# Direct marking of the first expert's rows, a row-tiled combine, and expert weights loaded in pairs of ring slots

## The diff under test

Four things are changed together.

- Router: the two token tiles' steps are issued side by side without a wait between them, the rank matmuls run on float32r operands in three matmuls instead of five, and the first item's one-hot matrix is computed from the rank directly. The root of the second norm comes ahead of the copy of the logits, and `turned_rows(0)` comes before the item table is done.
- Combine: the down product keeps its four 512-column pieces on four groups of 32 partitions and sums over f in PSUM. The combine then multiplies 32 rows at a time, each group with its own PSUM bank. The second token tile's combine is done within the next item (after its slot 0), the last one at the end.
- Weights: a partition holds eight neighbouring rows of w_gate_up (32 KB) instead of four (16 KB). A pair of slots is filled by one 4 MB transfer, except the first loads. The columns of h are ordered to fit.
- Output: the first token tile is stored as one transfer of 1 MB, the second in four pieces.

```diff
@@ -110,9 +110,13 @@
...
     def __call__(self, ins):
+        self.go(ins)
+        self.eng.wait_ge(self.sem, self.n)
+    def go(self, ins):
         self.n += 1
         ins.then_inc(self.sem, 1)
-        self.eng.wait_ge(self.sem, self.n)
@@ -1438,19 +1447,24 @@
...
-            sp.dma_start(gfp[:].rearrange("p (q j) -> p q j", q=4), i_["norm_ffn"][0].rearrange("(q p j) -> p q j", q=4, j=4)).then_inc(S("router_in"), 16)
+            sp.dma_start(gfp[:].rearrange("p (q j) -> p q j", q=2), i_["norm_ffn"][0].rearrange("(q p j) -> p q j", q=2, j=8)).then_inc(S("router_in"), 16)
...
+        def weight_runs(e, pair):
+            if pair < 2:
+                return gexp_w[bass.ds(e, 1), pair * 1024:(pair + 1) * 1024, :].rearrange("e (p k) c -> p (e k c)", k=8)
+            return down_w[bass.ds(e, 1), :, :].rearrange("e (p k) c -> p (e k c)", k=4)
...
-            if s_ < 4:
-                src = gexp_w[bass.ds(e, 1), s_ * 512:(s_ + 1) * 512, :].rearrange("e (p k) c -> p (e k c)", k=4)
-                dst = RING[:, s_, :] if place is None else place[:]
-            else:
-                src = down_w[bass.ds(e, 1), :, :].rearrange("e (p k) c -> p (e k c)", k=4)[:, (s_ - 4) * 4096:(s_ - 3) * 4096]
-                dst = RING[:, s_, :]
-            sp.dma_start(dst, src).then_inc(S(loaded or f"expert{s_}"), 16)
+            src = weight_runs(e, s_ // 2)[:, s_ % 2 * 4096:(s_ % 2 + 1) * 4096]
+            dst = RING[:, s_, :] if place is None else place[:]
+            sp.dma_start(dst, src).then_inc(S(loaded or f"pair{s_ // 2}"), 16)
+        def expert_pair(e, pair):
+            dst = RING[:, 2 * pair:2 * pair + 2, :].rearrange("p s c -> p (s c)")
+            sp.dma_start(dst, weight_runs(e, pair)).then_inc(S(f"pair{pair}"), 16)
@@ -1494,26 +1508,28 @@
...
-            expert_slot(0, k_ % 3)
+            expert_slot(0, k_ % 3, None, "first_pair" if k_ % 3 < 2 else None)
...
-        def expert(e, n, slots_=range(6)):
-            for s_ in slots_:
-                if s_ < 2:
-                    sp.wait_ge(S(f"used{s_}"), n - 1)
-                elif s_ < 4:
-                    sp.wait_ge(S(f"used{s_}"), n)
+        def expert(e, n, pairs=range(3)):
+            for pair in pairs:
+                if pair == 0:
+                    sp.wait_ge(S("used1"), n - 1)
+                elif pair == 1:
+                    sp.wait_ge(S("used3"), n)
...
-                    sp.wait_ge(S("down_done"), n * 4)
-                expert_slot(e, s_)
-        expert(2, 2, (0, 1))
-        expert(1, 1, (2, 3, 4, 5))
-        expert(2, 2, (2, 3, 4, 5))
+                    sp.wait_ge(S("down_done"), n)
+                expert_pair(e, pair)
+        for s_ in range(2):
+            sp.wait_ge(S(f"used{s_}"), 1)
+            expert_slot(2, s_)
+        expert(1, 1, (1, 2))
+        expert(2, 2, (1, 2))
@@ -1523,10 +1539,13 @@
...
+        sp.wait_ge(S("summed"), (nov + NE) * 8)
+        sp.dma_start(ov[:, 0, :], x_sb[:, 0, :]).then_inc(S("out_done"), 16)
...
-            sp.wait_ge(S("summed"), (nov + NE) * 8 + (2 * c - 4))
-            sp.dma_start(ov[:, :, c * 512:(c + 1) * 512], x_sb[:, :, c * 512:(c + 1) * 512]).then_inc(S("out_done"), 16)
-        sp.wait_ge(S("out_done"), 64)
+            sp.wait_ge(S("summed"), (nov + NE) * 8 + c + 1)
+            sp.dma_start(ov[:, 1, c * 512:(c + 1) * 512], x_sb[:, 1, c * 512:(c + 1) * 512]).then_inc(S("out_done"), 16)
+        sp.wait_ge(S("out_done"), 80)
@@ -1559,7 +1578,7 @@
...
         for tt in range(TT):
-            act.activation(h2[:, tt, :].rearrange("p (c j q) -> p c j q", c=4, j=4), x_sb[:, tt, :].rearrange("p (c q j) -> p c j q", c=4, j=4),
+            act.activation(h2[:, tt, :].rearrange("p (c j q) -> p c j q", c=2, j=8), x_sb[:, tt, :].rearrange("p (c q j) -> p c j q", c=2, j=8),
                            ACT.Copy, scale=stat[:, 8 + tt:9 + tt]).then_inc(S("n2_x"), 1)
@@ -1574,9 +1593,8 @@
...
             act.activation(sgm[:], px[1][:, 256:512].rearrange("p (h c) -> p h c", h=2)[:, :, 0:64], ACT.Sigmoid).then_inc(S("sig_done"), 1)
-            for c in range(4):
-                act.wait_ge(S("down_done"), n * 4 + (c + 1))
-                act.activation(yt[:, c % 2, :], pj[1][:, c % 2 * 512:(c % 2 + 1) * 512], ACT.Copy).then_inc(S("y_ready"), 1)
+            act.wait_ge(S("down_done"), n + 1)
+            act.activation(yt[:], pj[0][:, 0:512], ACT.Copy).then_inc(S("y_ready"), 1)
@@ -1613,15 +1631,17 @@
...
         pe.wait_ge(S("r_onehot"), V("r_onehot") + 1)
-        pe.matmul(px[0][:, 0:NE], C("before"), e12[:, 0, :], start=True, stop=True)
-        pe.matmul(px[0][:, NE:2 * NE], C("ones"), e12[:, 0, :], start=True, stop=False)
-        pe.matmul(px[0][:, NE:2 * NE], C("before"), e12[:, 1, :], start=False, stop=True)
-        pe.matmul(px[0][:, 2 * NE:3 * NE], C("ones"), e12[:, 0, :], start=True, stop=False)
-        pe.matmul(px[0][:, 2 * NE:3 * NE], C("ones"), e12[:, 1, :], start=False, stop=True).then_inc(S("r_rank"), 1)
+        e01 = e12[:].rearrange("p a e -> p (a e)")
+        pe.matmul(px[2][:, 0:2 * NE], before_r[:], e01, start=True, stop=False, skip_group_check=True)
+        pe.matmul(px[2][:, NE:3 * NE].rearrange("p (a e) -> p a e", a=2), ones_r[:], over(e12[:, 0, :], 1, [P, 2, NE]),
+                  start=False, stop=False, skip_group_check=True)
+        pe.matmul(px[2][:, 2 * NE:3 * NE], ones_r[:], e12[:, 1, :], start=False, stop=True, skip_group_check=True).then_inc(S("r_rank"), 1)
...
             pe.wait_ge(S("n2_x"), 2)
+            if type(n) is not int or n > 1:
+                pe.wait_ge(S("y_ready"), n - 1)
             pe.wait_ge(S("oh_ready"), n + 1)
@@ -1636,25 +1656,27 @@
...
-        def combine(n, c):
-            pe.wait_ge(S("y_ready"), n * 4 + (c + 1))
-            for tt in range(TT):
-                pe.wait_ge(S("summed"), n * 8 + (2 * c + tt + 1))
-                pe.matmul(px[2 + tt][:], ohwt[:, tt * P:(tt + 1) * P], yt[:, c % 2, :], start=True, stop=True).then_inc(S("combined"), 1)
+        def combine(n, tt):
+            for c in range(4):
+                pe.wait_ge(S("summed"), n * 8 + (4 * tt + c + 1))
+                mm = pe.matmul(sums[c], ohwt[c * 32:(c + 1) * 32, tt * P:(tt + 1) * P], yt[c * 32:(c + 1) * 32, :], start=True, stop=True)
+            mm.then_inc(S("combined"), 1)
...
             for s_ in range(4):
-                w, loaded = RING[:, s_, :], f"expert{s_}"
+                w = RING[:, s_, :]
                 if peeled == 1 and s_ < 2:
-                    w, loaded = ahead[s_][:], f"ahead{s_}"
-                    pe.wait_ge(S(loaded), 16)
-                elif peeled == 0 or s_ >= 2:
-                    pe.wait_ge(S(loaded), (n + 1) * 16)
-                else:
-                    pe.wait_ge(S(loaded), n * 16)
+                    w = ahead[s_][:]
+                    pe.wait_ge(S(f"ahead{s_}"), 16)
+                elif s_ == 0 and peeled == 0:
+                    pe.wait_ge(S("first_pair"), 32)
+                elif s_ == 0:
+                    pe.wait_ge(S("pair0"), n * 16)
+                elif s_ == 2:
+                    pe.wait_ge(S("pair1"), (n + 2) * 16)
                 for j in range(4):
@@ -1663,6 +1685,9 @@
...
                     mm.then_inc(S(f"used{s_}"), 1)
+                if s_ == 0 and peeled != 0:
+                    combine(n - 1, 1)
             choose_rows(n + 1)
@@ -1674,24 +1699,26 @@
...
             pe.wait_ge(S("act_ready"), n + 1)
+            for f in range(4):
+                g, h = f // 2, f % 2
+                if f == 0:
+                    pe.wait_ge(S("pair2"), (n + 2) * 16)
+                for c in range(4):
+                    mm = pe.matmul(pj[0][c * 32:(c + 1) * 32, 0:512], act_t[:, h, g * 32:(g + 1) * 32],
+                                   RING[:, 4 + g, h * 2048 + c * 512:h * 2048 + (c + 1) * 512], start=f == 0, stop=f == 3)
+            mm.then_inc(S("down_done"), 1)
             pe.wait_ge(S("ohwt_ready"), n + 1)
-            for c in range(4):
-                for f in range(4):
-                    g, h = f // 2, f % 2
-                    if c == 0 and h == 0:
-                        pe.wait_ge(S(f"expert{4 + g}"), (n + 1) * 16)
-                    mm = pe.matmul(pj[1][f * 32:(f + 1) * 32, c % 2 * 512:(c % 2 + 1) * 512], act_t[:, h, g * 32:(g + 1) * 32],
-                                   RING[:, 4 + g, h * 2048 + c * 512:h * 2048 + (c + 1) * 512], start=True, stop=True)
-                mm.then_inc(S("down_done"), 1)
-                if c:
-                    combine(n, c - 1)
-            combine(n, 3)
+            pe.wait_ge(S("y_ready"), n + 1)
+            combine(n, 0)
         choose_rows(0)
...
         item_pe(1, 1)
-        item_loop(pe, item_pe, 2)
+        nov = item_loop(pe, item_pe, 2)
+        pe.wait_ge(S("xt_ready"), nov + (NE + 1))
+        for c in range(4):
+            mm = pe.matmul(last_sums[c], ohwt[c * 32:(c + 1) * 32, P:2 * P], yt[c * 32:(c + 1) * 32, :], start=True, stop=True)
+        mm.then_inc(S("combined"), 1)
```

(96 more changed lines are left out.)

## The program it belongs to

```python
x = x + hybrid_mixer(h, ...)            # three token mixers, gated, projected to 2048
h = rmsnorm(x, norm_ffn[l])
x = x + hierarchical_moe(h, ...)

def hierarchical_moe(h, w_grp, b_grp, w_exp, b_exp, w_gate_up, w_down):
    xt = h.reshape(N, D)                                   # N = 256, D = 2048
    grp_prob = softmax(xt @ w_grp + b_grp)                 # 4 groups, best one is taken
    grp_w, grp_idx = lax.top_k(grp_prob, 1)
    exp_logits = (xt @ w_exp + b_exp)[..., 8 experts of the chosen group]
    top_w, top_idx = lax.top_k(softmax(exp_logits), 2)
    weights = grp_w * top_w / sum(top_w)
    combine = zeros(N, 32).at[token, expert_id].add(weights)
    for each group of 8 of the 32 experts:
        gate, up = split(xt @ w_gate_up[e])                # w_gate_up: 32 x 2048 x 1024
        act = silu(gate) * up * combine[:, e]
        y = y + act @ w_down[e]                            # w_down: 32 x 512 x 2048
    return y
```

## The kernel as it stood

| | |
|---|---|
| median of 3 runs | 1742.28 us (1742.11 to 1743.79) |
| the profiled execution's own time | 1745.15 us |
| its span | 1743.3 us |
| PE matmul busy | 1563.6 us (90%) |
| DVE / ACT / POOL busy | 616.9 / 575.8 / 620.9 us |
| bytes moved by DMA | 549.59 MB in 110871 packets |
| w_gate_up: 126 transfers of 2048 KB | 21.9 us from issue to landing |
| w_down: 64 transfers of 2048 KB | 15.2 us from issue to landing |

### Its profile

One profiled execution on the slowest core, in us unless ns is written; L12 is line 12 of the kernel. 1 busy time (PEld: TensorE's weight loads), 2 busy tenths in 40 slices (PEclk: granted clock), 3 DMA queues, 4 the chain that ended last, 5 costly groups with the idle time before them and its releaser, 6 DMA issues.

```text
span 1743.3 us, 27301 instructions
## 1 busy us (share of the span) xinstructions
PE 1563.6 (90%) x10756; PEld 938.1 (54%) x10756; DVE 616.9 (35%) x1088; ACT 575.8 (33%) x945; POOL 620.9 (36%) x482
## 2 busy tenths in 40 slices
PE   6999999999999999994988888988888989898988
PEld 5998888888877878872333232323232323232322
DVE  2461333446666625014332222222232223232323
ACT  5552454454454456433221211121212121212111
POOL 4895887687888889960000000000000000000000
PEclk9999999999999999996999898989898989898989
DMA  7853454444454488954999999999999999999996
GB/s 273 234 207 132 168 183 170 157 169 145 154 196 169 135 274 327 335 188 172 401 429 427 429 429 429 428 427 430 429 428 427 430 429 428 427 430 429 428 428 279
DMA packets 110871, 549.59 MB, mean 315 GB/s; under 512 B 19620, under 2 KB 21976, under 8 KB 85592
## 3 DMA queue, kind: packets, MB, share of 16 engines
q1 hardware_dynamic: 110552, 548.69, 79.4%
q10 hardware_dynamic: 256, 0.03, 0.0%
HBM read 540.28 MB, written 8.39 MB: 315 GB/s over the span
## 4 chain that ended last, share of the span: by engine, by line
PE 56%; DMA 32%; DVE 5%; ACT 2%; issue 2%; SPq 1%; POOL 1%; ACTq 0%; DVEq 0%
DMA ring<-in_w_down 31%; PE pj L463 24%; PE pj L1684 10%; PE px L1644 8%; PE pj L470 7%; PE px L1166 1%; PE px L1661 1%; SPq L1453 1%; POOL wr L427 1%; DVE zb L1132 1%; DMA ring<-in_w_in 1%; PE px L959 1%; DVE st L1180 1%; DVE wbuf L1101 1%; PE px L889 1%
## 5 line engine op out<-in xcount | busy, mean ns | idle before, releaser
L427 POOL TENSOR_TENSOR wr<-ring,wr 128x512 fp32r<-128x512 f32 (+1 forms) x472 | 617.1, 1336 | 152.6 <-ACT wr L422 147.5
L463 PE MATMUL pj<-wr,hr 128*128 128x512 f32 x1920 | 453.3, 393 | 2.7 <-ACT wr L422 1.4
L463 PEld LDWEIGHTS pj<-wr,hr 128*128 128x128 f32 x1920 | 355.7, 188 | 80.5 <-issue 5.0
L422 ACT ACTIVATE wr<-ring 128x512 fp32r<-128x512 f32 (+1 forms) x480 | 285.4, 616 | 253.4 <-PE pj L463 160.7
L1684 PE MATMUL pj<-ring,act_t 128*32 128x512 f32 x1024 | 213.3, 766 | 104.3 <-DVE ohwt L1826 49.0
L1832 DVE TENSOR_TENSOR x_sb<-x_sb,px 128x512 f32<-128x512 f32 x256 | 176.1, 688 | 337.0 <-PE px L1644 337.0
L1644 PE MATMUL px<-yt,ohwt 128*128 128x512 f32 x512 | 261.9, 640 | 0.0
L1661 PE MATMUL px<-ring,xt 128*32 128x256 f32 x4032 | 242.6, 392 | 13.4 <-DMA ring<-in_w_gate_up 12.3
L1661 PEld LDWEIGHTS px<-ring,xt 128*32 128x32 f32 x4032 | 128.6, 109 | 134.8 <-DMA ring<-in_w_gate_up 25.5
L1579 ACT ACTIVATE yt<-pj 128x512 f32<-128x512 f32 x128 | 76.4, 597 | 362.8 <-PE pj L1684 362.8
L1644 PEld LDWEIGHTS px<-yt,ohwt 128*128 128x128 f32 x512 | 89.4, 200 | 195.1 <-issue 102.8
(11 more groups left out here) (326 smaller groups left out, 882.9 us busy)
## 6 DMA issues: line engine op xcount, KB each, us to landing
ring<-in_w_gate_up SPq DMA_DIRECT2D x126, 2048.0 KB, 21.9
ring<-in_w_down SPq DMA_DIRECT2D x64, 2048.0 KB, 15.2
ring<-in_w_in SPq DMA_DIRECT2D x44, 2048.0 KB, 8.0
ring<-in_w_out SPq DMA_DIRECT2D x8, 2048.0 KB, 10.6
ring<-in_w_branch SPq DMA_DIRECT2D x8, 1024.0 KB, 6.4
gsb<-gates_d SPq DMA_DIRECT2D x12, 512.0 KB, 7.0
ring<-in_w_branch SPq DMA_DIRECT2D x8, 512.0 KB, 6.7
ahead<-in_w_gate_up SPq DMA_DIRECT2D x2, 2048.0 KB, 7.9
```

The costliest lines, as they stand in the source:

```text
L422: act.activation(half(hi), src, ACT.Copy).then_inc(S("split_hi"), 1)
L427: e.tensor_tensor(half(lo), src, half(hi).bitcast(F32), ALU.subtract).then_inc(S(done), 1)
L463: mm = pe.matmul(bank[:, tt * 512:(tt + 1) * 512], a_(ah, tt), wu[wh], start=first and n == 0, stop=last and n == 2)
```

## On the chip

Faster: a run takes 1.0% less time than it did.

| | before | after |
|---|---|---|
| median, this comparison | 1743.9 us (6 runs, 1742.11 to 1750.55) | 1729.76 us (6 runs, 1720.72 to 1732.56) |
| ratio | | 0.9897, 95% interval 0.9871 to 0.9924 |
| profiled execution's own time / span | 1745.15 / 1743.3 us | 1732.42 / 1730.6 us |

The account below looks back on a forecast made before the run. From the first expert on, the prediction took the kernel as bound by expert weight loads, DMA engines busy at 428 GB/s. Its sum was 1742.3 - 11.6 - 3.1 - 1.7 - 2.0 = 1723.9, predicted as 1724 us, range 1716 to 1731.

Parts of the forecast that it names:

- The earlier start: Between mixer and first expert: first rows marked straight from the rank product, so the experts start 11.6 us earlier, about 802.8.
- Longer runs: Weight stream: longer runs and larger transfers take 2 us off, though the steady stream shows no gaps.
- The gap early in the stream: Stream from 820 to 870 us, at 402 GB/s: lighter combine matmuls free slots sooner and close it, 3.1 us.
- The tail: After the last landing: projection 5.6, copy 0.6, combine 1.0, eight additions, together 12.7 for 13.9; with smaller last store, 1.7 us.

## Looking back

### Why the prediction was right in its total, and which of its steps missed

The main causes of the gain of 14.1 us are two. First, the weight stream starts 11.6 us earlier, because the first expert's rows are chosen as soon as the scalings of h end: with the marking put back behind the finished table, 29.4 us passed from the mixer's last addition to the first expert matmul, against 20.8 with the change and 32.3 before. Second, the stream moves the same bytes in 9.5 us less, because a DMA packet carries 32 KB instead of 16: with the runs cut back to 16 KB (two 2 MB transfers per pair) the stream took 910.7 us, against 901.5 with the change and 911.0 before; with 4 MB transfers and only w_gate_up, two thirds of the bytes, in 16 KB runs it took 907.3. A tail that grew by 1.3 us and a mixer that ended 2.6 to 7.1 us later in the traces compared took some of it back.

The total forecast, 1724 us with a range of 1716 to 1731, held the 1729.76 us measured, and in part by luck. The forecast took 18.4 us off start, stream and tail together; the traces show 19.2 and 19.8 us, by the one taken of before. But within this sum the longer runs gave some 7 us more than forecast, and the early gap and the tail some 2 and 3 us less, so that the errors cancelled. And the mixer's delay, for which there was no term, brought the time near the upper end of the range.

- The earlier start (11.6 us forecast): measured 11.56, by the path forecast. The scalings begin 5.34 us after the mixer's last addition begins, instead of 7.45, as the root now comes ahead of the copy of the logits (2.1 us; in the second trace of the kernel before it was 8.71 us). 8.7 us are the direct marking and the earlier gain, by the run that undid the two. The rest, some 0.8 us, was not taken apart; the steps issued side by side are the likely place.
- Longer runs (2 us forecast, on the ground that the steady stream had no gaps): this step failed. A stream without gaps can still get faster per byte. A 16 KB packet took 614.7 ns and a 32 KB packet 1217.3 ns, which is 426.5 against 430.7 GB/s over 16 engines, 1% of a 900 us stream. Cutting the runs back to 16 KB cost 8.9 us from the first weight packet to the last. The Trainium skill, "DMA: Bandwidth & Descriptors", section "Why small descriptors are slow (HBM only)", describes a fixed cost of each packet inside the engine; the trace agrees that a packet more costs time, 12 ns here for each 32 KB sent as two packets, though it doesn't show where in the engine. The Trainium skill, "DMA: Bandwidth & Descriptors", section "Where 436 GB/s comes from", puts the ceiling of the SBUF ports at 435 GB/s, and the 430.7 of the long packets lie just under it.
- The gap early in the stream (3.1 us forecast, 3.0 by its own rows): this step was too large. The rate from 820 to 870 us did rise, from 402 GB/s to 434, and to 419 with 16 KB packets and the lighter TensorE. But from the first weight packet to the last that kernel took 905.2 us, against 906.1 and 906.2 in the two traces of the kernel before. So the lighter TensorE by itself gave about 0.9 us, less than traces with the same packets differ by (896.2 to 898.0 us in the four with 32 KB). Another 0.3 us of what was won is lost ahead of the first transfer, issued 3.7 us after the first expert matmul instead of 3.45.
- The tail (1.7 us less forecast): this step failed. From the last down matmuls' start to the end of the span passed 19.2 us after the change against 17.9 and 17.8 in two traces before, and 17.2 to 17.4 in three traces of variants with the same tail. Counted from the last weight packet's end it is 18.1 to 19.7 us against 18.3 and 18.4. So no gain is shown, and the trace after lost 1.3 us. In it 16.4 us passed from the last down matmuls' start to the last addition's end, instead of 13.9, while the last store got 1.2 us shorter (2.80 us behind the last addition instead of 4.02). The down matmuls took 5.4 us (5.6 forecast) and the row-tiled combine 1.5 us for four matmuls side by side (1.0 forecast; before, two full ones took 1.9). What was overlooked is where the last combine stands: behind the loop, after a read of the number of further items and a branch over a second loop. TensorE stood still for 4.06 us between its last two combines, and VectorE's eight additions fell into two groups. With the number read ahead of the loop, 2.73 us were left; with read, branch and second loop gone, the gap was gone and the additions ended 12.2 us after the start of the down matmuls, close to the 12.7 forecast. In each of the five traces with the gap, one 16 KB packet of the instruction queue ended 1.6 to 1.7 us before TensorE went on, and without the second loop there was none. That points to a fetch of the instructions behind the skipped loop; it isn't shown apart from the branch.
- The mixer (no term): one addition of VectorE from SBUF and to SBUF took 14.54 us instead of 1.5 in the trace after. GpSimd ran 18 instructions from 635.56 to 658.06 without a gap, and the addition ended 1.1 us behind them. It isn't the change's doing: the kernel before, profiled again, shows 13.97 us in the same place, while a variant of the changed kernel took 2.01 us there. Of eight traces in all, six show it, one of the two of the kernel before among them. GpSimd has no gaps in the other two either. There one of its instructions takes 2.3 us instead of 1.3 beside the addition, so it is GpSimd that is held, for 1 us (here in the variant, whose addition ran from 642.35 to 644.36):

```profile
643.24 2.28 POOL L433 TENSOR_TENSOR wr<-ring,wr 128x512 fp32r<-128x512 f32 x1
```

  A trace with the long addition and one without it are several microseconds apart for this alone (the mixer's last addition began at 786.54 against 782.08 before, and at 785.19 to 789.14 against 780.57 with the change), so the difference of two single profiles (12.7 us or 16.6 us, by the one taken of before) can't be read to better than that. The spread of the medians' runs may have the same source; as few of them were traced, it isn't shown. The Trainium skill, "SBUF — State Buffer", section "Who interferes with whom", says that an instruction of VectorE with two SBUF inputs and one of GpSimd that reads SBUF exclude each other; the traces agree, and show that the wait can last over a chain of GpSimd instructions, not over one alone.

### What to carry to other kernels

In a stream that already fills the DMA engines, look at the time of one packet: if the layout in HBM lets a partition take twice the neighbouring rows in one run, the stream gets faster even where no gap is left to close (about 1% here, from 16 KB to 32 KB); larger transfers alone didn't give it here. What stands between the end of one stage and the first release of a buffer of the next is worth its full length when the stream behind it sets the end (11.6 us here); give the first item a path of its own. Don't leave work of the critical tail behind a value read and a branch over a skipped loop (3.5 to 4.1 us here), or at least read the value early. And profile a kernel more than once before a difference of some microseconds is put down to a change.

### What the runs showed of the hardware that was not expected

- A weight packet of 16 KB took 614.7 to 615.0 ns and one of 32 KB 1217.0 to 1217.3 ns on average in every trace, whether the transfer was of 2 or 4 MB and TensorE busy for 684 or 553 of 790 us.
- Between the last instruction of a loop and the first behind it, with a register read and a branch over a second loop, TensorE stood still for 3.5 to 4.1 us, of which the read is 0.8 to 1.3 us. One 16 KB packet of the instruction queue lies in each of these gaps.
- One instruction of VectorE was held about 13 us while GpSimd's instructions followed one another without a gap; it finished 1.1 us behind the last of them (658.06 to 659.15). In two of eight traces the same instruction took 1.5 and 2.0 us beside just such a row of GpSimd instructions, one of which took 2.3 us in place of 1.3. What decides which of the two waits, the traces don't show.
- TensorE's granted clock fell from 0.91 to 0.85 in the steady stream, a mean of stretches at 2.4 and at 1.2 GHz; TensorE was busy 557 of 790 us there, and 684 before:

```profile
900.00:1690.00 790.00, 684.07 (x5393) 249.60 (x5394) 222.56 (x458) 155.20 (x213) 0.00 (x0) 0.91 1.01 428
```

- The last down matmuls took 5.35 us in the trace after, where the granted clock was 0.50 (1.2 GHz) from 1711.5 to 1714.0 us, and 3.69 us in three traces of variants, where it was 1.00 over them. The final combine, behind the gap, ran at 0.50 too and took 2.1 us, where the one ahead of the gap took 1.5.
